# A hybrid attention and convolution layer: last input weights in K's stage buffers, a third buffer for the first Q, tiles 8 to 11 behind the gate, and a respaced convolution stage

## Chip, cores and metric

One Trainium2 chip, all 8 of its cores. A core pair works on one of the four batch entries, each core on half of its query blocks. The time is that of the slowest core in device microseconds; before the change it is 1082.31 us, the median of three runs (1080.83 to 1082.38). The kernel is written at the level of single engine instructions and semaphores, so what waits for what is stated in the code.

## What is computed

Cut to what matters; x is 4 x 4096 x 1024 in float32.

```python
xn = rms_norm(h, g_mix_norm)
q, k, v, u = split(xn @ w_in, [512, 1024, 1536])        # w_in: 1024 x 2560; 8 heads x 64
q, k = partial_rope(q), partial_rope(k)
attn = moba_attention(q, k, v)      # own 256-block causal + the 3 past blocks with the best gate q . mean(k)
a, g = split(u + b_glu, 2)
c = causal_depthwise_conv31(a * sigmoid(g)) + b_dw
conv = swish(layer_norm(c, g_ln, b_ln))
h = h + concat([attn, conv]) @ w_out
h = h + square(relu(rms_norm(h, g_mlp_norm) @ w_mlp_in)) @ w_mlp_out
return rms_norm(h, g_final)
```

## The kernel before

**Stages.** A core projects all 4096 rows of its batch entry for K and V, and its own 2048 rows for Q and the two halves "g" and "a" of the convolution's input. The rows are cut into 32 tiles of 128 (and two halo tiles), four tiles to a piece p; pieces 2c and 2c+1 serve attention chunk c of four. Chunk c has 512 query rows, eight heads, and per head 3, 7, 11 or 15 units; a unit is one exponential of up to 1024 columns. The projections of chunk c+1 run between the units of chunk c. In the last chunk the convolution stage takes their place. The output projection and the MLP follow.

**The list.** Everything ahead of the MLP stands in one list of slots. Slot 0 is the projections of chunk 0, in an order written out by hand; slot 1 begins those of chunk 1; each later slot is one attention unit with the items that ride along. Every engine walks the whole list and takes the parts of an item that are its own, in order: TensorE and VectorE an item in its own slot, ScalarE behind the exponential of the next one. So the place of an item in the list sets the order on five queues at once. SyncE issues nearly all DMAs, and waits on semaphores before it issues: what stands behind a waiting issue waits too.

**Items that the text speaks of.** `ldx j` loads row tile j into one of nine slots (SyncE), `sq` squares and sums it (ScalarE, then two small operations of GpSimd), `sc` scales it (VectorE, L963), `tr` transposes it (TensorE L635, evacuated by VectorE or ScalarE). `ldw g` loads half a group of w_in into two of eight 8 KB stage buffers, `cw` casts it (ScalarE L822, VectorE L979). The five groups in order are V, K, Q, g, a. `jp` and `job` are the two halves of a projection (L657, L662); K and Q are evacuated into a buffer kb of two slots, and `kw` writes a slot to DRAM with five DMAs. `gate`, `mx`, `sel` work out the selected blocks (gate scores at L675, evacuated at L1011); `bt` transposes the bias (evacuated at L1036), `bw` and `br` write it to DRAM and read it back, `qr` reads the queries, `ka` a head's keys. The first QK product (L601) of chunk 0 needs `ka`, `qr` and `br`. An "a" evacuation ends in a transpose into hTt (L1184); `hp` copies hTt into hTp (GpSimd, L1371), `hw` writes that to DRAM.

**Convolution stage**, in the last chunk, whose first unit has slot E0. `wt` loads half a table of taps in float32 (SyncE), `wb` casts it (GpSimd L1395), `bd` spreads it to block diagonals (VectorE L1050), `cp` and `cv` are the 16 convolution blocks (L698, L699; evacuated at L1080 into yv), `s1`, `sqy`, `s2` row sums (L1086, L1059, L1090), `mom`, `lnm`, `lnr`, `lnd`, `lnx`, `lne` the moments, `ls`, `ln`, `th`, `co` the normalisation (L1114, L1121, L1126, L1129), tanh (ScalarE L849) and product (L1136) of each of the four channel tiles. `wol` and `woc` load and cast w_out (SyncE, GpSimd L1405), `h1` loads the residual tiles, `w1` the first MLP weights. In the output projection L742 is TensorE's product, L1252 VectorE's addition, L1259 the scaling, L907 the transposing DMA of ScalarE's queue.

The attention's exponentials are L870, products L601 and L624, and a head is copied out of PSUM at L1219 and rescaled by GpSimd (`fin`, L1384).

## Time and profile before

| | |
|---|---|
| median of 3 runs | 1082.31 us |
| the profiled execution's own time | 1082.24 us |
| its span on the slowest core | 1080.7 us (cores 1073.8 to 1080.7) |
| busy: TensorE, VectorE, ScalarE, GpSimd | 1011.0, 619.9, 522.3, 151.5 us |
| mean granted TensorE clock by core | 0.985 to 0.993 |
| HBM read, written | 103.91 MB, 17.63 MB |

The busy shares are means over stages with different limits. For a change of this kind the reader needs the windows by stage, then who releases the idle engine in each. Numbers in brackets behind an instruction of a timeline are the engine's idle time ahead of it and what ended that.

### The profile page before, as it was taken

What the parts mean: (1) busy time and instruction counts of PE and PEld (TensorE: products, weight loads), DVE (VectorE), ACT (ScalarE), POOL (GpSimd) and SP (SyncE); (2) the same over time, 40 slices, a digit from 0 to 9 for tenths busy, and PEclk for the clock granted to TensorE, in tenths of its full rate; (3) what the DMA queues carried; (4) which work ended last, traced back from release to release, by engine and by line L of the source; (5) the groups of instructions that cost most, each with busy time, mean ns of one, the idle gap of its engine ahead of it and who ended that gap; (6) DMA issues with size and microseconds to landing.
All of it is one profiled execution on the core that took longest, in us unless ns stands there. A gap on an engine that the chain in (4) does not pass through costs nothing.

```text
span 1080.7 us, 17738 instructions; the slowest of 8 cores (1073.8 to 1080.7 us)
## 1 busy us (share of the span) xinstructions
PE 1011.0 (94%) x5362; PEld 475.4 (44%) x5362; DVE 619.9 (57%) x982; ACT 522.3 (48%) x697; POOL 151.5 (14%) x222
## 2 busy tenths in 40 slices
PE   3987989999999999899889999999999999999995
PEld 2443444454444454454334444444444444444442
DVE  2674446426432233699945656565656565656587
ACT  4643346566766768788983432222222222222143
POOL 2122014103210030401531200000000000000023
PEclk9998999999999999999999999999999999999999
DMA  8987344315422212634487943131313131312034
GB/s 265 315 222 217 99 118 106 117 61 142 112 73 74 51 46 59 209 101 119 115 275 163 222 89 114 38 117 40 117 40 117 39 118 39 117 40 79 1 131 181
DMA packets 71403, 126.95 MB, mean 117 GB/s; under 512 B 24048, under 2 KB 36976, under 8 KB 70768
## 3 DMA queue, kind: packets, MB, share of 16 engines
q1 hardware_dynamic: 54128, 121.57, 36.6%
q10 hardware_dynamic: 17184, 4.25, 2.8%
q8 instruction: 47, 0.77, 0.3%
q14 instruction: 44, 0.36, 0.1%
HBM read 103.91 MB, written 17.63 MB: 112 GB/s over the span
## 4 chain that ended last, share of the span: by engine, by line
PE 75%; DMA 7%; DVE 6%; issue 5%; ACT 3%; POOL 1%; SPq 1%; ACTq 0%; DVEq 0%; POOLq 0%
PE ps_JB L759 19%; PE ps_SA L778 19%; PE ps_SA L601 9%; PE ps_JB L662 9%; PE ps_OB L624 7%; PE ps_JB L657 4%; DMA sb_BIG<-sb_BIG 2%; ACT sb_BIG L870 2%; DMA sb_BIG<-x_loc 2%; PE ps_SA L742 2%; PE ps_JB L624 1%; PE ps_TB L635 1%; DVE sb_BIG L1319 1%; PE ps_SA L657 1%; PE ps_SA L662 1%
## 5 line engine op out<-in xcount | busy, mean ns | idle before, releaser
L870 ACT ACTIVATE sb_BIG<-ps_SA 128x1024 bf16<-128x1024 f32 (+1 forms) x288 | 278.3, 998 | 67.5 <-PE ps_SA L601 49.8
L778 PE MATMUL ps_SA<-sb_BIG 128*128 128x512 bf16 x1024 | 227.6, 379 | 3.6 <-DVE sb_BIG L1319 1.8
L759 PE MATMUL ps_JB<-sb_BIG 128*128 128x512 bf16 x1024 | 226.9, 379 | 1.2 <-ACT sb_BIG L915 1.2
L915 ACT ACTIVATE sb_BIG<-ps_JB 128x512 f32<-128x512 f32 x128 | 76.1, 596 | 300.3 <-PE ps_JB L759 296.8
L601 PE MATMUL ps_SA<-sb_BIG 80*128 80x512 bf16 (+3 forms) x640 | 176.8, 357 | 12.3 <-ACT sb_BIG L870 10.0
L1319 DVE TENSOR_TENSOR sb_BIG<-ps_SA,sb_BIG 128x1024 f32<-128x1024 f32 x128 | 156.5, 1224 | 53.3 <-PE ps_SA L778 53.0
L759 PEld LDWEIGHTS ps_JB<-sb_BIG 128*128 128x128 bf16 x1024 | 100.0, 98 | 122.5 <-issue 2.1
L1267 DVE TENSOR_TENSOR sb_BIG<-sb_BIG 128x512 bf16<-128x512 f32 x128 | 88.4, 692 | 114.2 <-ACT sb_BIG L915 114.0
L778 PEld LDWEIGHTS ps_SA<-sb_BIG 128*128 128x128 bf16 x1024 | 96.8, 98 | 128.9 <-issue 23.4
L662 PE MATMUL ps_JB<-sb_BIG 128*128 128x512 bf16 x544 | 135.3, 382 | 6.4 <-DVE sb_BIG L1180 3.4
L624 PE MATMUL ps_OB<-sb_BIG 128*128 128x512 bf16 (+3 forms) x512 | 133.2, 350 | 3.5 <-DVE sb_BIG L1219 3.2
L601 PEld LDWEIGHTS ps_SA<-sb_BIG 80*128 80x128 bf16 x640 | 56.2, 98 | 84.8 <-issue 50.2
L662 PEld LDWEIGHTS ps_JB<-sb_BIG 128*128 128x128 bf16 x544 | 51.8, 97 | 66.8 <-issue 10.9
L1426 POOL TENSOR_SCALAR sb_st<-sb_st 128x1 f32<-128x1 f32 x32 | 9.4, 293 | 483.7 <-ACT sb_BIG L947 427.6
L624 PEld LDWEIGHTS ps_OB<-sb_BIG 128*128 128x128 bf16 x512 | 46.8, 98 | 48.6 <-issue 9.6
L742 PE MATMUL ps_SA<-sb_BIG 128*128 128x512 bf16 x256 | 55.6, 379 | 0.6 <-DVE sb_BIG L1252 0.6
L657 PE MATMUL ps_JB<-sb_BIG 128*128 128x512 bf16 x208 | 53.9, 391 | 1.8 <-DVE sb_BIG L979 1.8
L1219 DVE COPY sb_BIG<-ps_OB 128x512 f32<-128x512 f32 x28 | 19.3, 690 | 53.6 <-PE ps_OB L624 53.6
L1349 POOL TENSOR_SCALAR sb_st<-sb_st 128x1 f32<-128x1 f32 x34 | 8.2, 242 | 273.1 <-ACT sb_BIG L811 272.0
L811 ACT ACTIVATE sb_BIG<-sb_BIG 128x1024 bf16<-128x1024 f32 x34 | 35.8, 1053 | 16.1 <-DMA sb_BIG<-x_loc 15.6
L1384 POOL TENSOR_TENSOR sb_BIG<-sb_BIG 64x512 bf16<-64x512 f32 x28 | 39.3, 1405 | 29.4 <-DMA sb_BIG<-r_scratch 22.3
L963 DVE TENSOR_SCALAR sb_BIG<-sb_BIG,sb_st 128x1024 bf16<-128x1024 f32 x34 | 28.4, 836 | 18.9 <-POOL sb_st L1351 18.9
(136 smaller groups left out, 907.8 us busy)
## 6 DMA issues: line engine op xcount, KB each, us to landing
sb_BIG<-w_m SPq DMA_DIRECT2D x32, 1024.0 KB, 5.3
sb_BIG<-x_loc SPq DMA_DIRECT2D x48, 512.0 KB, 6.1
sb_BIG<-w_in SPq DMA_DIRECT2D x10, 1024.0 KB, 13.7
y<-sb_BIG SPq DMA_DIRECT2D x15, 512.0 KB, 2.7
sb_BIG<-r_scratch SPq DMA_DIRECT2D x16, 256.0 KB, 4.4
sb_BIG<-k_scratch SPq DMA_DIRECT2D x8, 512.0 KB, 5.7
sb_BIG<-wtap SPq DMA_DIRECT2D x8, 512.0 KB, 6.3
sb_BIG<-w_out SPq DMA_DIRECT2D x8, 512.0 KB, 6.1
```

The costliest lines, as they stand in the source:

```text
L601: ins = pe.matmul(SA[wi % 2][:, col:col + w], lhsT=KA[0:80, n % 2, kt * 128:(kt + 1) * 128], rhs=QP[0:80, c % 2, h, q0:q0 + w], start=True ...
L624: ins = pe.matmul(ob[:, q0:q0 + w], lhsT=VF[:, v0:v0 + 128], rhs=PTb[:, wi % 3, col:col + w], start=(g == 0 and pi == 0), stop=(g == nu - ...
L657: ins = pe.matmul(b, lhsT=xnT[:, p % 2, k, 128 * idx:128 * (idx + 1)], rhs=WIN[:, k, 1024:1536], start=(k == 0), stop=(k == 7))
L662: ins = pe.matmul(b, lhsT=WIN[:, k, w0:w0 + 128], rhs=xnT[:, p % 2, k, :], start=(k == 0), stop=(k == 7))
L742: ins = pe.matmul(SA[i % 2][:, half * 512:(half + 1) * 512], lhsT=MIX[:, k, 128 * i:128 * (i + 1)], rhs=WO[:, k, half * 512:(half + 1) * 5 ...
L759: ins = pe.matmul(JB[ft % 2][:], lhsT=W1B[fb % 2][:, k, ft * 128:(ft + 1) * 128], rhs=HN[:, k, 512 * tc:512 * (tc + 1)], start=(k == 0), s ...
L778: ins = pe.matmul(SA[ti % 2][:, half * 512:(half + 1) * 512], lhsT=FF[:, ii % 2, ft, 128 * ti:128 * (ti + 1)], rhs=W2B[:, fb % 2, ft, half ...
L870: a_exp.on(act.activation(out=PTb[:, wi % 3, 0:w], in_=SA[wi % 2][:, 0:w], func=AF.Exp, scale=0.125))
L915: a_rl.on(act.activation(out=rl[:, ft % 2, :], in_=JB[ft % 2][:], func=AF.Relu))
L1267: v_ff.on(dve.tensor_tensor(out=FF[:, ii % 2, ft, :], in0=rl[:, ft % 2, :], in1=rl[:, ft % 2, :], op=ALU.mult))
L1319: v_acc.on(dve.tensor_tensor(out=H1[i], in0=SA[ti % 2][:], in1=H1[i], op=ALU.add))
L1384: p_fin.on(pool.tensor_tensor(out=MX[r0:r0 + 64, h // 2, 512 * c:512 * (c + 1)], in0=un[r0:r0 + 64, un_slot(n), :], in1=rbc[r0:r0 + 64, q ...
```

## The change

Five things, in one edit.

1. The last weight group ("a") is staged in the two buffers of group 1 (K), where it shared those of group 2; the first query read, into the same memory, therefore waits for all casts.
2. The first Q goes to a third kb slot, laid over the probability buffer. The write of the first K goes out after the weight loads.
3. Tiles 8 to 11 are loaded, squared, scaled and transposed later in slot 0: loads behind the weights, transposes behind the gate, with the two transpose banks swapped.
4. hTt has two buffers; the first four h writes are issued by ScalarE, the last two of them in slot 1. ScalarE's warm-up no longer waits for the identity matrix.
5. In the convolution stage the taps and w_out are loaded by casting DMAs of GpSimd's queue, without GpSimd casts, the taps into six buffers; blocks are spread over 52 slots from slot 10, not 40 from 14; `co` is halved; tanh and product of channel tiles 2 and 3 come behind the last unit, in the order (2,0), (3,0), (2,1), (3,1); TensorE starts two output tiles with the attention half of the contraction, then waits for six halves. The loads of tiles 6 to 9 of x and of the first W1 move behind them.

```diff
-        hTt = cv.get([128, 512], BF16)
+        hTt = cv.get([128, 2, 512], BF16)
-        WGRP = [(1024, (0, 1)), (512, (2, 3)), (0, (4, 5)), (2048, (6, 7)), (1536, (4, 5))]
+        WGRP = [(1024, (0, 1)), (512, (2, 3)), (0, (4, 5)), (2048, (6, 7)), (1536, (2, 3))]
-        wtb = BIG[:, off_junk // 2: off_junk // 2 + 2048].rearrange("p (k c a t) -> p k c a t", k=2, c=16, a=2)
+        wtb = [BIG[:, o // 2: o // 2 + 1024] for o in [off_junk, off_junk + 2048] + [off_QP + 2048 * i for i in range(4)]]
+        WTB = [0, 1, 2, 3, 4, 5, 0, 1]
+        kbs = [kb[:, 0], kb[:, 1], PTb.rearrange("p a t -> p (a t)")[:, 0:2048].rearrange("p (a t) -> p a t", a=4)]
...
+            ("cw", 2, 0), ("ldw", 3, 0), ("ldw", 3, 1), ("ldw", 4, 0), ("ldw", 4, 1), ("ldx", 8), job_half(0, 1, "K", 0),
+            ("kw", 0), ("ldx", 9), job_half(1, 1, "K", 0), job_half(0, 1, "K", 1),
...
+            ("cw", 2, 1), ("kw", 1), ("ldx", 10), ("ldx", 11), job_half(1, 1, "K", 3), ("cw", 3, 0), job_half(0, 1, "Q", 0),
+            job_half(1, 1, "Q", 0), ("ka", 0), ("ka", 1), job_half(0, 1, "Q", 1), job_half(1, 1, "Q", 1),
+            job_half(0, 1, "Q", 2), ("km", 0), ("cw", 3, 1), job_half(1, 1, "Q", 2), ("oh",), job_half(0, 1, "Q", 3),
+            job_half(1, 1, "Q", 3), ("kw", 2), ("cs", 2), ("gate", 0), ("qr", 0), ("cw", 4, 0), ("mx", 0, 0), ("sq", 8), job_half(0, 1, "g", 0),
+            ("cw", 4, 1), ("mx", 0, 1), ("sq", 9), job_half(1, 1, "g", 0), ("mx", 0, 2), job_half(0, 1, "a", 0),
+            ("mx", 0, 3), ("sel", 0), ("bw", 0), ("br", 0), ("sc", 8), job_half(1, 1, "a", 0), ("hp", 0), ("sq", 10), ("ldx", 12),
+            ("von", 0), job_half(0, 1, "g", 1), ("sc", 9), ("ldx", 13), job_half(1, 1, "g", 1), ("sq", 11),
+            job_half(0, 1, "a", 1), ("bt", 0), job_half(1, 1, "a", 1), ("hp", 1), ("sc", 10), ("tr", 8), job_half(0, 1, "g", 2), ("sc", 11),
+            job_half(1, 1, "g", 2), ("tr", 9), job_half(0, 1, "a", 2), ("hw", 0), job_half(1, 1, "a", 2), ("hp", 2), ("tr", 10),
+            job_half(0, 1, "g", 3), job_half(1, 1, "g", 3), ("tr", 11), ("hw", 1), job_half(0, 1, "a", 3), job_half(1, 1, "a", 3), ("hp", 3),
+            ("ldx", 14), ("cs", 3), ("ldx", 15), ("ldx", 16),
...
-        slots.append((None, [job_half(n, 2, "K", i) for i in range(2) for n in range(2)]))
+        slots.append((None, [job_half(n, 2, "K", i) for i in range(2) for n in range(2)] + [("hw", 2), ("hw", 3)]))
...
+        at(-6, ("wt", 0), ("wt", 1))
+        at(0, ("cvc",), ("ht", 0), ("ht", 1), ("bz",), ("wt", 2))
...
+        def cs(u, k):
+            return 10 + (3 * u + k) * 52 // 48
...
         for k in range(8):
-            at(64 if k < 2 else 78 + 3 * k, ("wol", k))
-            at(76 + 2 * k if k < 2 else 82 + 3 * k, ("woc", k))
+            at(66 + 4 * k, ("wol", k))
...
+        for ct, half in CO[4:]:
+            at(120, ("th", ct, half))
+        for ct, half in CO[4:]:
+            at(120, ("co", ct, half))
+        at(119, ("h1", 10), ("h1", 11))
+        at(120, ("h1", 6), ("h1", 7), ("w1", 0), ("h1", 8), ("h1", 9), ("w1", 1))
...
+        def kb_slot(g):
+            return 2 if g == 2 else g % 2
...
+        def write_h(eng, n):
+            c, ct = divmod(n, 4)
+            eng.wait_ge(p_hp.h, n + 1)
+            d_ht[n % 2].on(eng.dma_start(out=h_s[ct, :, c], in_=hTp[:, n % 2, :]), 16)
...
-            pe.wait_ge(p_wo.h, 8)
-            pe.wait_ge(v_cv.h, 4)
+            pe.wait_ge(d_wo.h, 128)
...
-            outproj(0)
-            outproj(1)
+            outproj(0, range(4))
+            outproj(1, range(4))
+            pe.wait_ge(v_cv.h, 6)
+            outproj(0, range(4, 8))
+            outproj(1, range(4, 8))
...
-            act.wait_ge(d_ident.h, 16)
-            act.activation(out=warm[:], in_=ident[:, 0:1], func=AF.Square)
+            act.wait_ge(p_const.h, 1)
+            act.activation(out=warm[:], in_=ones1[:], func=AF.Square)
...
+                elif kind == "wt":
                     k = item[1]
-                    own_done(p_wb)
-                    pool.wait_ge(d_wt[k % 2].h, 16 * (k // 2 + 1))
                     if k == 0:
                         pool.wait_ge(a_sq.h, NT)
                         pool.wait_ge(v_sel.h, 28)
-                    if k >= 2:
-                        pool.wait_ge(v_bd.h, k - 1)
-                    p_wb.on(pool.tensor_copy(out=wtb[:, k % 2], in_=wtap[:, k % 2]))
+                    if k == 2:
+                        pool.wait_ge(t_qk.h, head_end[23])
+                    if k >= 6:
+                        pool.wait_ge(v_bd.h, k - 5)
+                    d_wt[WTB[k]].on(pool.dma_start(out=wtb[WTB[k]], in_=wtap_d[k // 2, :, 1024 * (k % 2):1024 * (k % 2) + 1024]), 16)
...
-                elif kind == "woc":
+                elif kind == "wol":
                     k = item[1]
-                    own_done(p_wo)
-                    pool.wait_ge(d_wo[k % 2].h, 16 * (k // 2 + 1))
                     pool.wait_ge(t_cv.h, 16)
-                    p_wo.on(pool.tensor_copy(out=WO[:, k, :], in_=wo_stg[:, k % 2, :]))
+                    d_wo.on(pool.dma_start(out=WO[:, k, :], in_=w_out_v[:, k, :]), 16)
...
-                        sp.wait_ge(a_wc.h, 10 + 2 * hf)
-                        sp.wait_ge(v_wc.h, 10 + 2 * hf)
+                        sp.wait_ge(a_wc.h, 6 + 2 * hf)
+                        sp.wait_ge(v_wc.h, 6 + 2 * hf)
...
                     if c == 0:
-                        sp.wait_ge(a_wc.h, 8)
-                        sp.wait_ge(v_wc.h, 8)
+                        sp.wait_ge(a_wc.h, 20)
+                        sp.wait_ge(v_wc.h, 20)
```

## Rows read from the trace of the kernel before

**Rows 1.** Windows: length, busy (count) by engine, granted clock, DMA share, GB/s.

```profile
23.40:65.30 41.90, 41.11 (x253) 21.14 (x251) 29.55 (x92) 24.20 (x40) 5.24 (x12) 1.00 0.96 304
65.30:85.80 20.50, 17.46 (x88) 8.19 (x89) 12.80 (x34) 8.20 (x12) 5.62 (x11) 0.92 0.76 178
85.80:109.60 23.80, 17.65 (x106) 8.99 (x105) 11.73 (x29) 10.13 (x15) 5.42 (x12) 0.86 0.72 227
...
427.00:439.20 12.20, 11.51 (x54) 4.12 (x52) 5.24 (x8) 12.04 (x14) 2.34 (x2) 1.00 0.87 279
439.20:492.10 52.90, 46.04 (x436) 25.43 (x436) 47.63 (x61) 39.37 (x40) 11.80 (x10) 0.97 0.41 113
492.10:566.30 74.20, 66.66 (x308) 26.63 (x306) 57.12 (x43) 68.30 (x73) 27.01 (x13) 0.95 0.60 185
566.30:635.00 68.70, 67.42 (x312) 30.28 (x312) 40.46 (x50) 26.43 (x44) 13.96 (x32) 1.00 0.85 184
```

**Rows 2.** Chain of waits, 40 to 125 us: start, duration, what.

```profile
53.13 12.50 DMA sb_BIG<-x_loc
...
93.46 8.54 DMA sb_BIG<-x_loc
```

**Rows 3.** Timeline of TensorE, 50 to 140 us.

```profile
68.34 5.30 PE L662 MATMUL ps_SA<-sb_BIG 128*128 128x512 bf16 x16 [3.09 <-ACT sb_BIG L822]
...
85.82 0.54 PE L601 MATMUL ps_SA<-sb_BIG 80*128 80x512 bf16 x2
...
92.45 3.49 PE L662 MATMUL ps_JB<-sb_BIG 128*128 128x512 bf16 x8 [3.01 <-DVE sb_BIG L1151]
...
105.63 0.74 PE L635 MATMUL ps_TB<-sb_ident,sb_BIG 128*128 128x128 bf16 x8 [2.27 <-DVE sb_BIG L963]
```

**Rows 4.** Timeline of VectorE, 44 to 96 us.

```profile
62.77 0.69 DVE L1011 TENSOR_TENSOR sb_BIG<-ps_TB,sb_BIG 128x512 f32<-128x512 f32 x1
...
69.20 0.75 DVE L963 TENSOR_SCALAR sb_BIG<-sb_BIG,sb_st 128x1024 bf16<-128x1024 f32 x1
...
73.97 0.42 DVE L1036 COPY sb_BIG<-ps_TB 128x512 bf16<-128x512 bf16 x1 [1.52 <-PE ps_TB L683]
...
89.47 0.71 DVE L1184 STREAM_TRANSPOSE sb_BIG<-sb_BIG 128x512 bf16<-128x512 bf16 x1 [5.41 <-POOL sb_BIG L1371]
```

**Rows 5.** Timeline of ScalarE at the start.

```profile
6.51 1.28 ACT L863 ACT_TABLE_LOAD   x1 [6.51 <-DMA sb_ident<-ident]
...
19.70 1.34 ACT L822 ACTIVATE sb_BIG<-sb_BIG,sb_vecs 128x512 bf16<-128x512 f32 x2 [1.72 <-DMA sb_BIG<-w_in]
```

**Rows 6.** Timeline of SyncE's queue: the bias out and back.

```profile
74.48 0.35 SPq L1490 DMA_DIRECT2D b_scratch<-sb_BIG  x1
...
80.89 0.32 SPq L1494 DMA_DIRECT2D sb_BIG<-b_scratch  x1
```

**Rows 7.** DMA issues, 35 to 85 us: size of one, median us to landing.

```profile
sb_BIG<-b_scratch SPq DMA_DIRECT2D x1, 128.0 KB, 3.2
```

**Rows 8.** Timeline of VectorE, 425 to 500 us: block diagonals.

```profile
447.59 4.88 DVE L1050 COPY sb_BIG<-sb_BIG 32x1024 bf16<-32x1024 bf16 x4 [2.98 <-POOL sb_BIG L1395]
...
475.32 1.70 DVE L1050 COPY sb_BIG<-sb_BIG 32x1024 bf16<-32x1024 bf16 x4
```

**Rows 9.** Timeline of TensorE, 436 to 505 us.

```profile
440.06 0.60 PE L601 MATMUL ps_SA<-sb_BIG 80*128 80x512 bf16 x2
...
449.46 0.60 PE L601 MATMUL ps_SA<-sb_BIG 80*128 80x512 bf16 x2
453.35 0.19 PE L698 MATMUL ps_JB<-sb_BIG 128*128 128x64 bf16 x1 [3.29 <-DVE sb_BIG L1080]
```

**Rows 10.** Timeline of ScalarE, 436 to 568 us.

```profile
521.21 1.05 ACT L849 ACTIVATE sb_BIG<-sb_BIG 128x1024 f32<-128x1024 f32 x1
...
557.07 8.67 ACT L870 ACTIVATE sb_BIG<-ps_SA 128x1024 bf16<-128x1024 f32 x9 [0.42 <-PE ps_SA L601]
```

**Rows 11.** Waits, 566 to 700 us: in total, times, longest.

```profile
DVE sb_BIG L1259 <- DMA sb_BIG<-sb_BIG: 6.9, 4, 2.3
```

More of the change, by code:

```diff
@@ L272, in build_program @@
         v_u, v_hm, v_hT, v_hal, a_hg = sem("v_u"), sem("v_hm"), sem("v_hT"), sem("v_hal"), sem("a_hg")
-        d_kb = [sem("d_kb%d" % i) for i in range(2)]
+        d_kb = [sem("d_kb%d" % i) for i in range(3)]
         d_ht = [sem("d_ht%d" % i) for i in range(2)]
@@ L571, in build_program, with kb_uses, wait_kb @@
         WORDER = "VKQga"
+        def kb_slot(g):
+            return 2 if g == 2 else g % 2
+        def kb_uses(g):
+            return sum(1 for i in range(g) if kb_slot(i) == kb_slot(g))
+        def wait_kb(eng, g):
+            eng.wait_ge(d_kb[kb_slot(g)].h, 80 * (kb_uses(g) + 1))
         def kb_wait(eng, p, kind):
             g = kbg_no[(p, kind)]
-            if g >= 2:
-                eng.wait_ge(d_kb[g % 2].h, 80 * (g // 2))
-                if KBG[g - 2][1] == "Q":
-                    eng.wait_ge(t_gate.h, KBG[g - 2][0] // 2 + 1)
-            return g % 2
+            if kb_uses(g) > 0:
+                last = max(i for i in range(g) if kb_slot(i) == kb_slot(g))
+                wait_kb(eng, last)
+                if KBG[last][1] == "Q":
+                    eng.wait_ge(t_gate.h, KBG[last][0] // 2 + 1)
+            return kb_slot(g)
+        def write_h(eng, n):
+            c, ct = divmod(n, 4)
+            eng.wait_ge(p_hp.h, n + 1)
+            d_ht[n % 2].on(eng.dma_start(out=h_s[ct, :, c], in_=hTp[:, n % 2, :]), 16)
         ITEMS = [(fb, tc) for fb in range(8) for tc in range(4)]
@@ L834, in piece @@
                         slot = kb_wait(act, p, "Q")
-                        a_ev.on(act.activation(out=kb[:, slot, idx, :], in_=b, func=AF.Copy))
+                        a_ev.on(act.activation(out=kbs[slot][:, idx, :], in_=b, func=AF.Copy))
                     elif jk == "g":
@@ L1154, in job_evac @@
                     if jk == "Q":
-                        v_rot.on(dve.tensor_tensor(out=kb[:, slot, 0, :], in0=t1, in1=t2, op=ALU.add))
+                        v_rot.on(dve.tensor_tensor(out=kbs[slot][:, 0, :], in0=t1, in1=t2, op=ALU.add))
                     else:
@@ L1181, in job_evac @@
                     wait_read(dve, item)
-                    if n >= 1:
-                        dve.wait_ge(p_hp.h, n)
-                    v_hT.on(dve.transpose(out=hTt, in_=hTb))
+                    if n >= 2:
+                        dve.wait_ge(p_hp.h, n - 1)
+                    v_hT.on(dve.transpose(out=hTt[:, n % 2, :], in_=hTb))
                 elif jk == "h":
```

183 lines of the change are left out of this document (74 added, 109 removed).

## The prediction, made before the changed kernel ran

> **What bounds the kernel now.** I read the windows by stage first [rows 1]. From 635 us on the MLP is bound by TensorE, and the change doesn't reach it. Three stretches lose time. In the 44.3 us from 65.3 to 109.6 TensorE is busy 35.1 us, so it is idle 9.2, and the granted clock of 0.92 and 0.86 costs another 20.5 x 0.08 + 23.8 x 0.14 = 5.0. From 439.2 to 492.1 VectorE is busy 47.6 of 52.9 us and ScalarE only 39.4. From 492.1 to 566.3 ScalarE is busy 68.3 of 74.2. Each slot of the last attention chunk is one exponential; with the 12.2 us ahead of them these two stretches hold its 120 slots: 139.3 us.
>
> The chain of waits says who sets the first stretch: loads of row tiles of x, twice [rows 2]. The timeline of TensorE gives its three stops: 3.09 us before the "a" projections, for a cast of ScalarE that stood behind the square of tile 10; 3.01 us for the K evacuation; 2.27 us for tile 15 [rows 3]. Ahead of the second one VectorE had waited 5.41 us in L1184, for the single hTt to be emptied by GpSimd [rows 4], which waited in turn for an h write that SyncE had issued late. After each stop the matmuls run at the 1.2 GHz level: 16 take 5.30 us at 68.34, eight 3.49 us at 92.45, both behind 3 us of idleness.
>
> **The change, part by part.** The sums are against the profiled execution: span 1080.7, its own time 1082.24, 0.07 below the median of the three runs, 1082.31. The 1.5 us around the span stay.
>
> *Start.* The warm-up no longer waits for ident, so the 1.28 us table load runs ahead of it and the first square can start up to that much earlier. But the second half of V's weights is cast at 19.70, after 1.72 us of waiting for its own DMA [rows 5], and that doesn't move. Bounds 0 and 1.3; I take 0.6.
>
> *Up to the attention.* Ahead of the last weight group there are no more loads of tiles 8 and 9 and no first K write, 1.5 MB, at the 304 GB/s of the saturated stage [rows 1] about 5 us. Group 4 doesn't wait for the cast of group 2, as it has K's stage buffers, and its second cast on ScalarE has the square of tile 8, loaded right behind the weights, ahead of it and not that of tile 10. The 3.09 goes, but isn't all won: VectorE is late next. It evacuates the gate at 62.77 and the bias at 73.97, 11.2 us later, after 1.52 of waiting for TensorE and some 0.4 more [rows 4]. Then it has a pair of casts more in between and one more scaling; the scaling takes 0.75 and the pair, with as many columns, about that: 11.2 - 1.9 + 1.5 = 10.8. From about 62.1 (the start's 0.6 earlier) it reaches the bias at 72.9. The bias goes by SyncE to DRAM at 74.48 and back at 80.89 [rows 6], landing 3.2 later [rows 7], at 84.1: this trip moves 1.1 earlier, to 83.0. TensorE, which now has the transposes of tiles 8 to 11 behind the gate, stops there, as I follow the order of the list, for the second casts (0.7), the selection (0.7), the bias bank (0.6), tile 10's scaling and bank (1.3), and reaches the first QK at about 84.5, against 85.82 [rows 3]: 1.3 earlier, with 1.5 of room on the bias.
>
> SyncE: the query read now stands ahead of the bias write and waits for the Q write to land and for the last casts; queued behind it are the bias write, its read, and tiles 12 to 16. In return the first four h writes leave that queue for ScalarE's, which is busy 10.1 of 23.8 us there [rows 1], so they are hidden.
>
> *First chunk.* With the h writes on ScalarE and two hTt, VectorE's 5.41 goes, with it TensorE's 3.01 and half of the slow 3.49. Tile 15's load was issued at 93.46, behind the h writes, and took 8.54 [rows 2]; now it can go out right after the bias read, some 10 us earlier, and its 2.27 and the slow matmuls behind it go. Sum for the stretch: 14.2 lost now, less the stops that I see left, 0.7 + 0.7 + 0.6 + 1.3, 0.9 for the first exponential and 0.5 before the gate = 4.7: 9.5, with the start 10.1. I take **8.5**, since small stops may draw some slow clock too. Bounds 3 (first QK waits for the bias until 88) and 13.
>
> *Convolution stage.* The taps and w_out come by casting DMAs of GpSimd's queue, and sixteen GpSimd casts go. The convolution is spread over 52 slots instead of 40 and begins at slot 10 instead of 14. So VectorE's 47.6 us of work in that stretch, of which the row sums of the last channel tile fall behind it, meets some 54 us: it no longer sets the pace. One L1050 took 4.88 us where another took 1.70 [rows 8], because GpSimd was rescaling heads; that meeting remains and costs perhaps 1 us of bank wait instead of 3.29 [rows 9]. A slot then costs what it cost where VectorE wasn't late: nine from 440.06 to 449.46 with convolution, 1.044 us each [rows 9]. Without convolution ScalarE sets it: nine exponentials in 8.67 us, 0.96 each [rows 10]. Slots 0 to 9: 9.6. Slots 10 to 61: 52 x 1.044 + 2 of stops = 56.3. Slots 62 to 119: 58 x 0.96 = 55.7, four tanh of 1.05 that stay = 4.2, and an estimated 2 for moments and clock = 61.9. Sum 127.8, against 139.3: **11.5**. Bounds: 5, if the first part keeps half of what its present slot costs above 1.04; 16, if nothing but the exponentials counts.
>
> Four tanh and four half "co" (1.1 us each, estimated from VectorE's full ones) move behind the last exponential. TensorE covers them with 16 matmuls of two output tiles, 3.5 us; two tanh (2.1), a head copy and two half "co" just fit. Without that cover they would cost 3.
>
> *After the attention.* Tiles 6 to 9 of x and the first W1, 4 MB, now load behind the last "co", at 304 GB/s 14 us of DMA, into a stretch where the queues are 0.85 busy [rows 1] and VectorE already waits 6.9 us for the transposing DMAs [rows 11]. The first 14 us there are half empty. I charge **1.5**; bounds 0 and 7.
>
> Sum: 1082.2 - 8.5 - 11.5 + 1.5 = 1063.7.
>
> **A rule that speaks against it.** The 4.88 us of L1050 against 1.70 [rows 8] show that VectorE's copies and GpSimd hinder each other. The Trainium skill has it ("SBUF — State Buffer", section "Who interferes with whom") that the two hold one port pair exclusively, and (section "SBUF: two separate sides") that a DMA issued by GpSimd starves for descriptors meanwhile, 3.1 us instead of 0.62. By the row the change only takes GpSimd work away, 1063.7; by the rule sixteen loads would be 2.5 us late each, 40 us in all, spread ahead of their due times, and cost something only as in rival 4.
>
> **Rivals.**
> 1. *The bias trip becomes the gate.* The query read waits for the Q write in a full queue and keeps the bias write behind it; first QK at 88: 3.5 idle and 1.7 of slow clock. 1068.9. For it: only 1.5 us of room. Against: VectorE frees the bias no earlier than 72.9 anyway, and the query read is then due. Chance 0.18.
> 2. *The crowd behind the attention.* x and W1 delay the transposes: 7 instead of 1.5, 1069.2. For it: the 6.9 us [rows 11]. Against: nearly all of these waits were hidden from TensorE. Chance 0.14.
> 3. *VectorE still paces the convolution*, 5 instead of 11.5: 1070.2. Chance 0.12.
> 4. *Slower: GpSimd's loads are late.* This trace has no DMA of GpSimd's. Its price lies between 0 and the longest delay in which GpSimd had a part, 4.88 [rows 8]. TensorE waits for all eight pieces of w_out before its first output matmul; they are issued from slot 66, with 54 slots or 55 us to go and some 5 of rescaling among them: 6.2 us each is hidden. 8 x price must exceed 50 + 18.5, at 8.6 us each, to make the kernel slower; at 10 us it takes 1063.7 + 30 = 1094. That is twice the longest row: 0.03.
> 5. *Little is won anywhere*, three of these together, 1079 to 1084: 0.03.
> My forecast, with 1056 to 1068 as its own range, holds 0.50.
>
> **How the numbers follow.** The range may leave out 2 in 10: from 1055 (both gains 4 better) to 1073 (rival 3, with half of rival 1). Within 0.2%, 2.2 us, a measurement of this kernel can't tell a change from none: faster 0.95 (all but rival 4 and part of 5), same 0.02, slower 0.03.
>
> **What the changed profile would show.** Right: no stop over 1.5 us at the "a" projections; L1184 without a wait; first QK between 83 and 86; tile 15 without a stop; the last chunk in 124 to 131 us, with VectorE under 90% busy between first and last convolution block; output matmuls right behind the last product. Wrong: QK waiting for the bias read; TensorE waiting for w_out; L1259 waiting well over 7 us, with stops of L742; slots with convolution still above 1.2 us.

## The result, and the profile after

The changed kernel takes 1088.4 us (median of 19 runs), the kernel before 1082.7 (also 19) beside it on the same chip; the ratio is 1.004, 95% interval 1.0025 to 1.0055. Three of the one's and two of the other's runs fell into a slower state of the chip, which the medians include and the ratio leaves out. The changed kernel is slower, by 0.4% or some 4.3 us. The forecast of 1063.7 was wrong in size and in sign. The profiled execution took 1084.6 us, its span is 1083.0; the slowest core is core 6, where it was core 7 before.

The windows by stage of the changed kernel, with the columns of [rows 1]; the cuts are at the first QK, 12.2 us ahead of the first convolution matmul, at the first and last of these, and at the start and end of the output projection:

```profile
23.40:65.30 41.90, 40.28 (x237) 19.73 (x235) 27.93 (x92) 22.87 (x40) 5.32 (x10) 1.00 0.96 299
65.30:87.60 22.30, 18.50 (x103) 8.67 (x102) 17.89 (x39) 8.76 (x13) 9.97 (x17) 0.92 0.69 184
87.60:109.60 22.00, 19.61 (x133) 10.65 (x134) 11.24 (x30) 12.54 (x18) 3.94 (x8) 1.00 0.86 273
...
420.60:432.80 12.20, 7.27 (x31) 2.43 (x32) 4.32 (x9) 8.45 (x9) 0.54 (x1) 0.99 1.06 230
432.80:486.50 53.70, 53.70 (x487) 30.15 (x488) 47.20 (x61) 48.41 (x49) 5.58 (x5) 0.97 0.27 69
486.50:555.00 68.50, 62.22 (x282) 24.91 (x279) 53.01 (x42) 60.02 (x63) 17.87 (x13) 0.93 0.44 108
555.00:625.00 70.00, 57.90 (x258) 25.38 (x258) 38.10 (x45) 24.05 (x40) 10.72 (x29) 0.90 0.86 212
```

Three rows show where things went. The stretch before the convolution has TensorE busy 7.3 of 12.2 us with the DMA engines full. The convolution itself now keeps TensorE busy for all of its 53.7 us, where it was busy 46.0 of 52.9 [rows 1]; it is spread over more slots, so it isn't shorter by itself. And the output projection, which took 55 us in the kernel before, takes 70, at a granted clock of 0.90.

One core against another misleads here, since the cores of one execution differ by several us. So I took six instants from the timeline of TensorE on each of the eight cores, and the median over the cores of the distances between them. A "job" is a projection matmul group; MLP is the stage behind the output projection. This table is used for every run below:

| us, median of 8 cores | first QK (lowest to highest) | first QK to last projection job | last job to first convolution matmul | convolution | to the output projection | projection to MLP (lowest to highest) | MLP to end |
|---|---|---|---|---|---|---|---|
| before | 85.1 (83.0 to 86.0) | 326.4 | 22.8 | 51.8 | 75.4 | 55.3 (55.2 to 56.4) | 459.2 |
| after | 86.8 (86.0 to 89.7) | 321.9 | 21.7 | 53.8 | 67.4 | 68.8 (66.2 to 69.9) | 458.9 |

Up to the last job the change wins 1.9 us (411.0 to 409.1), from there to the output projection 7.0 (150.1 to 143.1, taken per core), and behind the attention it loses 13.5. No core of the changed kernel has under 66.2 us in that last stretch and no core of the kernel before has over 56.4. The sum is +4.6. That it comes so near to the measured +4.3 is in part chance: it is made of medians over the cores of one execution each, and in these two executions the slowest core's span grew by only 2.3 (1080.7 to 1083.0) and the median core's by 3.5 (1076.9 to 1080.4).

**The first QK.** The chain of waits of the changed kernel (start, duration, what):

```profile
73.32 3.33 DMA q_scratch<-sb_BIG
76.83 0.64 SPq L1511
77.57 5.25 DMA b_scratch<-sb_BIG
82.88 4.29 DMA sb_BIG<-b_scratch
87.60 0.54 PE ps_SA L620 x2
```

And its timeline of TensorE over 50 to 140 us, some of the pieces that stand behind a stop (the idle time is in brackets):

```profile
64.80 3.61 PE L681 MATMUL ps_SA<-sb_BIG 128*128 128x512 bf16 x16 [0.37 <-DVE sb_BIG L1005]
...
76.98 0.61 PE L654 MATMUL ps_OB<-sb_ident,sb_BIG 128*128 128x128 bf16 x8 [2.07 <-DVE sb_BIG L996]
87.60 0.54 PE L620 MATMUL ps_SA<-sb_BIG 80*128 80x512 bf16 x2 [0.99 <-DMA sb_BIG<-b_scratch]
...
102.05 0.61 PE L654 MATMUL ps_TB<-sb_ident,sb_BIG 128*128 128x128 bf16 x8 [0.91 <-DVE sb_BIG L989]
```

The stops of 3.09, 3.01 and 2.27 [rows 3] are gone, as forecast. But the first QK comes later than before, not earlier. On core 6 it waits 0.99 us for the bias. VectorE began to move the bias out of PSUM at 72.01, as its timeline shows; SyncE issued the write 5.6 us after that:

```profile
72.01 0.42 DVE L1060 COPY sb_BIG<-ps_TB 128x512 bf16<-128x512 bf16 x1
```

In front of the write (77.57 in the chain) stands the read of the queries, L1511, which waits for the Q write to land.

The bias is only part of it. TensorE waits for it on three of the eight cores (2.47 us on core 3, 1.75 on core 4, 0.99 on core 6); on the other five it doesn't, and the first QK still begins at 86.0 to 87.3. What all eight have is a stop of 2.1 us before the transposes at 76.98 above, for VectorE to copy an earlier transposed tile out of the PSUM bank (L996).

**Before the convolution.** The chain and the waits of TensorE (in total, times, longest) around the last chunk's start:

```profile
421.49 10.15 DMA sb_BIG<-h_scratch
...
431.80 0.73 DVE sb_BIG L1088
...
432.77 0.21 PE ps_JB L717
```

```profile
PE ps_JB L717 <- DVE sb_BIG L1088: 4.9, 1, 4.9
```

The load of the gated channels took 10.15 us beside up to four loads of tap tables by GpSimd, and on all eight cores TensorE waits before the first convolution matmul, 1.7 to 4.9 us. GpSimd's queue, which is new, holds 37.9% of the DMA engines' time in 412 to 440 us:

```profile
q0 software_dynamic: 864, 1.57, 37.9%
q1 hardware_dynamic: 1161, 2.71, 36.3%
```

**Behind the attention.** TensorE, then VectorE, then SyncE's queue. A piece of the queue that holds several issues runs from the first to the last, with the waits between them inside; a single issue of a load takes 0.3 to 0.8 us here:

```profile
554.98 34.73 PE L762 MATMUL ps_SA<-sb_BIG 128*128 128x512 bf16 x160
601.81 23.30 PE L762 MATMUL ps_SA<-sb_BIG 128*128 128x512 bf16 x96 [12.10 <-DVE sb_BIG L1278]
```

```profile
577.15 0.75 DVE L1285 TENSOR_SCALAR sb_BIG<-sb_BIG,sb_st 128x1024 bf16<-128x1024 f32 x1 [3.30 <-DMA sb_BIG<-sb_BIG]
...
596.91 0.75 DVE L1285 TENSOR_SCALAR sb_BIG<-sb_BIG,sb_st 128x1024 bf16<-128x1024 f32 x1 [12.70 <-DMA sb_BIG<-sb_BIG]
```

```profile
557.30 2.92 SPq L1585 DMA_DIRECT2D sb_BIG<-x_loc  x4
560.31 0.69 SPq L1576 DMA_DIRECT2D sb_BIG<-w_m  x1
561.10 1.05 SPq L1585 DMA_DIRECT2D sb_BIG<-x_loc  x2
562.24 0.48 SPq L1576 DMA_DIRECT2D sb_BIG<-w_m  x1
565.17 0.67 SPq L1605 DMA_DIRECT2D r_scratch<-sb_rc  x1
576.93 1.10 SPq L1612 DMA_DIRECT2D sb_BIG<-r_scratch  x2
578.13 3.89 SPq L1585 DMA_DIRECT2D sb_BIG<-x_loc  x4
582.54 22.73 SPq L1576 DMA_DIRECT2D sb_BIG<-w_m  x2
```

Read from top to bottom: 5 MB go out in 5 us (x tiles 10 and 11, which went out at this point before as well, and the 4 MB that the change moved here). The write of the last reciprocals (8 KB, 565.17) stands behind them, and SyncE waits until 576.93 before it may spread them. In the kernel before this wait was 1.1 us. By then VectorE's additions, on which the loads of x tiles 12 to 15 wait, are so far on that these four are all released, and their 2 MB and the first 1 MB of W2 (582.54) go out as a second burst of 3 MB; the second half of W2 waits 21.9 us for ScalarE (L914) and goes out behind the stop. A transposing DMA issued in the middle of this burst, at 579.39, needs 17.43 us in the chain of waits:

```profile
579.39 17.43 DMA sb_BIG<-sb_BIG
```

The three buffers hn, in which the scaled tiles wait for their transpose, are full, VectorE waits 12.70 us to scale the next tile and stands ahead of its own additions, both pairs of PSUM banks stay full, and TensorE stops for 12.10. This stop is there on all eight cores, with 8.4 to 12.1 us in its longest piece. VectorE's scaling (L1285) waits 17.2 us in all, where it was 6.9 [rows 11]. In the kernel before x tiles 12 to 15 went out over 10.7 us, each as its tile's turn came.

### The profile page after: what moved, and what is told of

It reads as the page before. It is cut to its first block, busy times and chain, and to the rows that moved or that the text cites. A ratio compares the mean times of both kernels' runs of the same rounds, so it can differ in the third digit from the quotient of the medians.

```text
span 1083.0 us, 17670 instructions; the slowest of 8 cores (1075.4 to 1083.0 us)
## 1 busy us (share of the span) xinstructions
PE 1009.4 (93%) x5362; PEld 475.4 (44%) x5362; DVE 619.5 (57%) x986; ACT 522.6 (48%) x697; POOL 140.8 (13%) x222
## 4 chain that ended last, share of the span: by engine, by line
PE 76%; SPq 6%; DMA 5%; issue 4%; DVE 3%; ACT 3%; POOL 1%; ACTq 0%; DVEq 0%; POOLq 0%
PE ps_JB L780 19%; PE ps_SA L799 19%; PE ps_SA L620 10%; PE ps_JB L681 8%; PE ps_OB L643 8%; PE ps_SA L762 4%; PE ps_JB L676 4%; ACT sb_BIG L896 3%; SPq L1459 2%; DMA sb_BIG<-sb_BIG 2%; PE ps_JB L643 1%; SPq L1469 1%; DMA sb_BIG<-h_scratch 1%; DVE sb_BIG L1345 1%; PE ps_TB L654 1%
## 5 line engine op out<-in xcount | busy, mean ns | idle before, releaser
L1345 DVE TENSOR_TENSOR sb_BIG<-ps_SA,sb_BIG 128x1024 f32<-128x1024 f32 x128 | 156.5, 1224 | 53.6 <-PE ps_SA L799 53.4
L799 PEld LDWEIGHTS ps_SA<-sb_BIG 128*128 128x128 bf16 x1024 | 96.8, 98 | 128.9 <-issue 23.4
L643 PE MATMUL ps_OB<-sb_BIG 128*128 128x512 bf16 (+3 forms) x512 | 135.5, 355 | 3.8 <-DVE sb_BIG L1245 3.1
L620 PEld LDWEIGHTS ps_SA<-sb_BIG 80*128 80x128 bf16 x640 | 56.7, 99 | 80.1 <-issue 46.3
L762 PE MATMUL ps_SA<-sb_BIG 128*128 128x512 bf16 x256 | 58.0, 390 | 12.1 <-DVE sb_BIG L1278 12.1
L762 PEld LDWEIGHTS ps_SA<-sb_BIG 128*128 128x128 bf16 x256 | 25.3, 100 | 44.8 <-issue 17.1
L835 ACT ACTIVATE sb_BIG<-sb_BIG 128x1024 bf16<-128x1024 f32 x34 | 35.7, 1051 | 11.2 <-DMA sb_BIG<-x_loc 10.3
```

The lines of the kernel that those rows point to most:

```text
L620: ins = pe.matmul(SA[wi % 2][:, col:col + w], lhsT=KA[0:80, n % 2, kt * 128:(kt + 1) * 128], rhs=QP[0:80, c % 2, h, q0:q0 + w], start=True ...
L643: ins = pe.matmul(ob[:, q0:q0 + w], lhsT=VF[:, v0:v0 + 128], rhs=PTb[:, wi % 3, col:col + w], start=(g == 0 and pi == 0), stop=(g == nu - ...
L762: ins = pe.matmul(SA[i % 2][:, half * 512:(half + 1) * 512], lhsT=MIX[:, k, 128 * i:128 * (i + 1)], rhs=WO[:, k, half * 512:(half + 1) * 5 ...
L799: ins = pe.matmul(SA[ti % 2][:, half * 512:(half + 1) * 512], lhsT=FF[:, ii % 2, ft, 128 * ti:128 * (ti + 1)], rhs=W2B[:, fb % 2, ft, half ...
L1345: v_acc.on(dve.tensor_tensor(out=H1[i], in0=SA[ti % 2][:], in1=H1[i], op=ALU.add))
```

## The experiments

Times are medians; ratios are to the kernel before, which ran beside each. Ranges behind them are 95% intervals. The columns of the profile's table for all of them:

| us, median of 8 cores | first QK | to last job | to convolution (lowest to highest) | convolution | to projection | projection to MLP (lowest to highest) |
|---|---|---|---|---|---|---|
| tail back | 85.8 | 322.1 | 22.2 (20.4 to 24.6) | 54.0 | 70.1 | 55.3 (55.2 to 56.3) |
| only the loads late | 86.8 | 322.9 | 22.2 (20.4 to 24.4) | 53.6 | 72.8 | 69.8 (63.7 to 72.9) |
| paced | 87.3 | 322.4 | 22.4 (20.5 to 23.4) | 53.6 | 67.0 | 79.3 (75.4 to 83.9) |
| start only | 87.2 | 322.1 | 22.8 (22.7 to 23.9) | 52.2 | 75.0 | 55.5 (55.3 to 56.2) |
| bias first | 85.3 | 326.2 | 22.6 (20.1 to 24.0) | 53.8 | 71.7 | 55.4 (55.2 to 55.8) |
| taps later | 86.0 | 321.8 | 18.7 (18.5 to 19.6) | 52.2 | 71.4 | 55.4 (55.2 to 56.5) |
| W1 alone late | 86.3 | 323.2 | 22.0 (20.4 to 23.5) | 53.7 | 72.3 | 56.7 (55.3 to 64.2) |
| bias first, taps later | 85.7 | 326.1 | 19.1 (18.7 to 19.5) | 52.3 | 72.7 | 55.3 (55.3 to 56.1) |
| taps later, tail late | 85.6 | 322.1 | 18.9 (18.6 to 19.4) | 52.2 | 66.6 | 69.3 (66.8 to 72.2) |
| reciprocals first | 86.0 | 322.4 | 19.1 (18.7 to 19.4) | 52.3 | 68.0 | 81.2 (69.5 to 84.9) |
| second burst spread | 86.2 | 323.0 | 19.0 (18.5 to 19.4) | 52.3 | 67.2 | 61.1 (60.1 to 64.2) |
| x held | 85.8 | 324.3 | 18.8 (18.6 to 19.1) | 52.3 | 69.8 | 55.3 (55.2 to 59.7) |

**1. The tail back.** The changed kernel with the last tanh, their products and the 4 MB of loads in slots again:

```diff
-        CO = [(0, 0), (0, 1), (1, 0), (1, 1), (2, 0), (3, 0), (2, 1), (3, 1)]
+        CO = [(0, 0), (0, 1), (1, 0), (1, 1), (2, 0), (2, 1), (3, 0), (3, 1)]
...
+            at((90, 97, 106, 114)[ct], ("th", ct, 0))
+            at((91, 98, 107, 115)[ct], ("th", ct, 1))
...
-        at(120, ("h1", 6), ("h1", 7), ("w1", 0), ("h1", 8), ("h1", 9), ("w1", 1))
+        at(110, ("h1", 6), ("h1", 7), ("w1", 0))
+        at(118, ("h1", 8), ("h1", 9), ("w1", 1))
```

> The changed kernel with one part undone: the last two channel groups' tanh and combining multiplies stand in the slots of the last chunk again (slots 106 to 117), and the loads of x tiles 6 to 9 and of the first W1 pair follow them there (slots 110 and 118) instead of standing behind the last slot. Theory (crowd): the 12.1 us stop of TensorE at 601.8 and the slower clock behind it come from 5 MB of loads that now start together at the end of the attention. With them back inside, the stop goes, the output projection takes about 56 us from its start to the first MLP product, as before; the attention ends about 3 to 4 us later (four tanh of 0.97 on ScalarE). Sum: 1088.4 - 14 + 3.5 = about 1077 to 1079. Rival (tanh and split): the four tanh behind the last exp cost it; the same number. Rival (elsewhere: start or convolution stage): the time stays near 1088.

1079.9 us, ratio 0.9967 (0.9951 to 0.9984). From the projection's start to the MLP it is 55.2 to 56.3 us on every core, and the stretch ahead of it is 2.7 longer. So without the late tail the change is a small gain, and the tail turned it into a loss.

**2. The loads alone late.** As 1, with tanh and products in the slots but the loads behind the last slot, in the changed kernel's order.

> As the run with the tail back, but the loads alone stay behind the last slot: the tanh and the combining multiplies are inside the attention, x tiles 6 to 9 and W1 start behind its end, in the changed kernel's order. Theory (crowd): the stop of about 12 us is there again, so 10 to 14 us slower than the run with the loads inside: about 1088 to 1092. Rival (tanh and split behind the last exp cost the time): as fast as the run with the tail back, about 1078.

1092.4 us, ratio 1.0080 (1.0061 to 1.0098), 12.5 us over run 1, from which it differs in the place of these loads alone. The stop is back. So it is the loads, not the tanh or the split of the first two output tiles.

**3. Paced.** The changed kernel with the reciprocals' write first and then the loads one by one, x tiles 10 and 11 among them:

```diff
             write_rc(7)
             spread_rc(7)
 
-            for i in range(12, 16):
-                sp.wait_ge(v_h1.h, i - 8)
+            sp.wait_ge(v_cv.h, 8)
+            for i in range(6, 16):
+                if i >= 8:
+                    sp.wait_ge(v_h1.h, i - 6 if i < 12 else i - 8 + 2)
                 load_h1(i)
+                if i in (8, 10):
+                    stage_w1(0, i // 2 - 4)
```

> The changed kernel with its tanh and combining multiplies behind the last slot as they are, but SyncE's order changed: the last reciprocals' write and spread first, then x tiles 6 to 15 one by one, each waiting for the addition of a tile 4 to 6 before it, with the two halves of W1 between. Same bytes, same start of the projection. Theory (crowd): the reciprocals' write lands in 1 to 2 us instead of 11.6, no transposing DMA takes over 10 us, VectorE's scale waits under 3 us, TensorE has no stop, and 56 us pass from the projection's start to the MLP, 14 fewer than the changed kernel's 70: about 1074 to 1077, faster than both kernels. Rival (the total of bytes in this stretch is too large, in whatever order): 1084 or more. Rival (tanh and split): about 1086.

1100.9 us, ratio 1.0142 (1.0118 to 1.0166): my theory failed here. The reciprocals' write did land in 1.4 us, but the projection takes 79.3 us, and instead of one stop there are six. Its waits of TensorE in 555 to 645 us:

```profile
PE ps_SA L760 <- DVE sb_BIG L1276: 21.1, 6, 7.3
```

In the changed kernel no transpose is issued in the first 12 us behind the attention (the first one goes out at 567.24). Pacing moved the loads out of these 12 us and beside the transposes, where a transpose took 18.2 us in the median.

**4. The start alone.** The kernel before with the changed first stage (weight groups' buffers, third K/Q buffer, two transpose buffers, new first list); the rest as in the kernel before.

> The kernel before with the first stage's part of the change alone (last weight group in K's stage buffers, third buffer for the first Q, two transpose buffers, the new first list); convolution stage and everything behind it as before. Prediction's term: 8.5 us less, of which the trace of the changed kernel shows 6.9 at the halo's jobs: 1082.5 - 7 = about 1075 to 1076, and everything behind it only shifted. Rival: an earlier first chunk gives nothing because a later load or engine takes it back: 1080 to 1083.

1082.1 us, ratio 0.9977 (0.9962 to 0.9992): 2.5 us won, not 7 or 8.5. The first QK comes at 85.7 to 91.4 us; on core 3 TensorE stands still for the bias, and on cores 5 and 7 as well (3.39 and 4.61 us):

```profile
91.38 0.90 PE L620 MATMUL ps_SA<-sb_BIG 80*128 80x512 bf16 x2 [4.91 <-DMA sb_BIG<-b_scratch]
```

**5. The bias first.** Run 1 with SyncE's order changed:

```diff
-("kw", 2), ("cs", 2), ("gate", 0), ("qr", 0), ..., ("sel", 0), ("bw", 0), ("br", 0),
+("kw", 2), ("bw", 0), ("cs", 2), ("qr", 0), ("br", 0), ("gate", 0), ..., ("sel", 0),
```

> The run with the tail back, with one order changed on SyncE's queue: the write of the gate's bias stands ahead of the read of the first queries instead of behind it. In the run with the tail back the first attention matmul comes at 85.6 to 88.0 us over the cores; in the start-only run at 85.7 to 91.4, and on its core 3 TensorE sat idle 4.91 us for the read of the bias, which was written at 79.75 though it stood ready at 73.3. Theory (the bias waits behind the queries' read): the write is issued near 76.5 instead of 79, its read follows 5.5 us later, and the first attention matmul comes at 84 to 86 on all cores, with 1 to 3 us less up to the last job of the chunks on the late cores; about 1077 to 1079 in all against 1079.9. Rival (the k or q path or TensorE's own work sets the first matmul): no core starts earlier, same time as the run with the tail back.

1079.8 us, ratio 0.9986 (0.9972 to 1.0001). The first QK comes earlier, as forecast (85.7 at the latest, where it was 88.0), and the time behind it is 4.1 us longer. Nothing is won. SyncE's queue on core 7 of this run:

```profile
71.77 0.48 SPq L1513 DMA_DIRECT2D b_scratch<-sb_BIG  x1
...
76.98 0.56 SPq L1517 DMA_DIRECT2D sb_BIG<-b_scratch  x1
77.63 1.32 SPq L1467 DMA_DIRECT2D sb_BIG<-x_loc  x3
...
80.12 14.04 SPq L1467 DMA_DIRECT2D sb_BIG<-x_loc  x3
```

The late bias had held back the x tiles behind it. Now three of them go out from 77.63 on and two more by 82.0, 2.5 MB. The piece of 14.04 us isn't issuing: its third tile waits 11.8 us for VectorE's scaling to free a slot:

```profile
SPq L1465 <- DVE sb_BIG L987: 11.8, 1, 11.8
```

What is late beside the early loads is an h write on ScalarE's queue. GpSimd, ScalarE and TensorE of the same core:

```profile
88.22 1.16 POOL L1395 COPY sb_BIG<-sb_BIG 128x256 bf16<-128x256 bf16 x2 [7.05 <-DMA h_scratch<-sb_BIG]
```

```profile
89.88 0.81 ACT L894 ACTIVATE sb_BIG<-ps_SA 128x768 bf16<-128x768 f32 x1 [2.63 <-POOL sb_BIG L1395]
```

```profile
90.83 0.90 PE L618 MATMUL ps_SA<-sb_BIG 80*128 80x512 bf16 x2 [2.36 <-ACT sb_BIG L894]
```

GpSimd's copy of the fourth "a" tile waits 7.05 us for the second h write to land. ScalarE has to issue the write of that copy before its next exponential, so the exponential is late, and TensorE, which needs the PSUM pair that it reads, stops 2.36 us; the granted clock in 90 to 100 us is 0.68. All eight cores show it: the copy begins at 86.8 to 90.3 us, where it began at 82.9 to 85.1 in run 1, and TensorE waits 2.8 to 4.9 us for these first exponentials, where it was 0.9. So, as these traces read, it is the change's own move of the h writes to ScalarE's queue that makes early x tiles costly; no run moves them back to test it.

**6. The taps later.** Run 1 with GpSimd's loads of the tap tables spread over the slots:

```diff
-        at(0, ("cvc",), ("ht", 0), ("ht", 1), ("bz",), ("wt", 2))
-        at(2, ("wt", 3))
+        at(0, ("cvc",), ("ht", 0), ("ht", 1), ("bz",))
+        at(8, ("wt", 2))
+        at(12, ("wt", 3))
```

(and tables 4 to 7 at slots 18, 22, 26, 30 instead of 7, 9, 10, 13)

> The run with the tail back, with GpSimd's loads of tap tables 2 to 7 issued at slots 8, 12, 18, 22, 26, 30 of the last chunk instead of 0, 2, 7, 9, 10, 13. In the changed kernel the load of the gated channels took 10.15 us beside them and TensorE sat idle 4.90 us before the first convolution matmul. From the last job's last matmul to the first convolution matmul it takes 20.4 to 24.6 us over the cores of the runs so far. Theory (tap loads crowd that load): the load takes under 6 us and the gap is 20.4 to 21 on every core, 1.5 us less in the median: about 1078 to 1079. Rival (the load is slow by its own descriptors, or VectorE's copies set the gap): the gap keeps its 21 to 24.

1069.7 us (4 runs), ratio 0.9885 (0.9865 to 0.9906): the fastest of all, 12.4 us under the kernel before by the ratio. The gap is 18.5 to 19.6 on every core and the convolution 52.2. DMA issues on the slowest core of this run, 418 to 430 us (KB each, median to landing):

```profile
sb_BIG<-h_scratch SPq DMA_DIRECT2D x2, 576.0 KB, 6.1
```

In the changed kernel the same two, in 421 to 432 us:

```profile
sb_BIG<-h_scratch SPq DMA_DIRECT2D x2, 576.0 KB, 10.5
```

Over the eight cores the medians of the two loads are 5.8 to 7.1 us here and 7.9 to 10.5 in the changed kernel.

I had expected 1.5 us of this edit; the table shows 3.5 in the gap and 1.8 in the convolution, of which 1.3 is lost again behind it (70.1 to 71.4). By the ratios it is 8.9 against run 1 (0.9967 to 0.9885). Part of the rest is that the cores lie closer together: over all executions that the ratios count, the slowest core's time is 7.0 us above the median core's span in run 1 and 4.5 here. The median core itself gains 6.8 (1071.7 to 1064.9), and of that some 3 us stay unexplained.

**7. W1 alone late.** Run 1 with 2 of the 4 MB behind the last slot.

> The run with the tail back, with one size changed: of the 4 MB that the changed kernel loads behind the attention, only the two 1 MB halves of W1 stand behind the last slot; x tiles 6 to 9 stay inside. From the projection's start to the MLP it took 55.3 us with nothing late and 63.7 to 72.9 (median 69.8) with 4 MB late. Theory A (the DMA engines have no time left in this stretch, so each late megabyte costs about the same): 2 MB give 60 to 64 us, and about 1085 to 1087 in all. Theory B (a burst: only what delays the reciprocals' write counts, and 1 MB less in the queue ahead of it is enough): 55 to 58 us, 1080 to 1082. Theory C (order of the x tiles alone): 55.3 us.

1083.6 us, ratio 1.0012 (0.9995 to 1.0029). The cores fall apart: six take 55.3 to 57.2 us, two 63.0 and 64.2. On the six no transpose took over 10.3 us and no core's TensorE waited over 1.5 us for the adders; on the two the longest transposes took 15.7 and 17.5 us and TensorE waited 5.4 and 7.1. So half of the bytes costs next to nothing or more than half of the loss, depending on whether a transpose gets caught. That fits neither A nor B as written: it looks like a threshold in one transpose's time, not a price per megabyte.

**8. Bias first and taps later.**

> The run with the tail back plus both small edits (bias write ahead of the queries' read; tap loads later). If both theories hold, the first attention matmul comes at 84 to 86 us, the gap ahead of the convolution is 20.4 to 21 us and the time is about 1076 to 1078, faster than the kernel before by 0.5%. If neither holds: 1080.

1074.2 us, ratio 0.9935 (0.9915 to 0.9956), slower than run 6. From the first QK to the last job the bias first costs 4.3 us here too (326.1 against 321.8), twice seen now.

**9. The taps later, the tail late.** The changed kernel with nothing but the taps' slots of run 6.

> The changed kernel with its tail as it is (4 MB behind the attention) and the tap loads at the later slots. It tests whether the two losses add. The tail cost 12.5 us between the two runs that differ in the loads alone (1092.4 and 1079.9), the tap loads cost 10.3 us (1079.9 to 1069.7). If they are independent: gap 18.6 us and convolution 52.2 us on every core, 66 to 70 us from the projection's start to the MLP, 1069.7 + 9 to 12 = about 1078 to 1082. If the tail's loss feeds on when the attention ends or on GpSimd's queue, the tail is under 62 us and the time under 1075.

1081.7 us, ratio 0.9990 (0.9969 to 1.0011). Both losses are seen apart from each other: 69.3 us in the tail beside the short gap. By the ratios the later taps are worth 5.4 us here and 8.9 between runs 1 and 6; the intervals are too wide to tell these apart. From the last job to the projection it is 137.5 us, 12.6 under the kernel before.

**10. The reciprocals first.** Run 9 with SyncE's write and spread of the last reciprocals ahead of the late loads and of x tiles 10 and 11, which follow unpaced.

> As the run with the tail late and the taps later, with one order changed: SyncE issues the last reciprocals' write and spread first and then all the late loads, without pacing, behind them. Theory (total and overlap with the transposes decide, as the paced run's 75 to 84 us say): the loads start some 14 us later and lie wholly beside the transposes; 72 to 82 us from the projection's start to the MLP, 4 to 12 us slower than its twin. Rival (the 11 us that the reciprocals' write spends behind the loads is the cause): under 62 us and 5 us or more faster than its twin.

1092.9 us, ratio 1.0107 (1.0070 to 1.0144); 81.2 us in the tail. The 11 us that the reciprocals wait behind the loads aren't what costs by themselves: letting them go first moves all the loads beside the transposes, which is worse.

**11. The second burst spread.** Run 9 with x tiles 12 to 15 and W2 waiting for later additions:

```diff
             for i in range(12, 16):
-                sp.wait_ge(v_h1.h, i - 8)
+                sp.wait_ge(v_h1.h, i - 4)
                 load_h1(i)
+            sp.wait_ge(v_h1.h, 12)
```

> As the run with the tail late and the taps later, with the second burst spread: x tiles 12 to 15 wait for the addition of the tile four before them (eight before, they waited for it in the twin) and W2 for the twelfth. Same bytes, same first burst. Theory (the second burst, 4 MB behind the spread within 5 us, is what made the transposes take 15 to 17 us): no transposing DMA over 10 us, no stop of 12 us, 57 to 62 us from the projection's start to the MLP, 5 to 10 us faster than its twin. Rival (the DMA engines have no free time left in this stretch, so the loss is the same wherever the bytes stand): 66 to 70 us and the twin's time.

1075.9 us, ratio 0.9931 (0.9903 to 0.9958), 6 us faster than its twin; 61.1 us in the tail, with the same bytes and the same first burst. The rival is out. (The text before the run counts the second burst as 4 MB; with W2's second half held back by ScalarE it is 3.) Median landing of a transposing DMA between 566 and 600 us, one row each from the kernel before, run 9, run 10 and this one:

```profile
sb_BIG<-sb_BIG ACTq DMA_TRANSPOSE x6, 6.2
```

```profile
sb_BIG<-sb_BIG ACTq DMA_TRANSPOSE x6, 7.5
```

```profile
sb_BIG<-sb_BIG ACTq DMA_TRANSPOSE x4, 24.2
```

```profile
sb_BIG<-sb_BIG ACTq DMA_TRANSPOSE x9, 5.7
```

With three hn buffers and a tile every 3.45 us a transpose may, by estimate, take about 3 x 3.45 = 10 us before TensorE notices; run 7 agrees. The median of run 9 is under that; its stop of 13.7 us comes from single ones caught in the burst, of which the longest took 19.0. In run 10 even the median is over it. Some 5.8 us of tail remain here over run 1: single transposes still take up to 14.7 us, and TensorE stops for up to 5.4.

**12. The x tiles held.** Run 8 with SyncE holding x tile 14 and all behind it until the first QK has ended.

> The run with the tail back, the taps later and the bias write first, with one wait more: SyncE holds x tile 14 and what stands behind it until the first attention matmul has ended. With the bias first, the three x tiles behind its read were issued at 77.6 instead of 82.4 us and the next three blocked the queue for 14.0 us instead of 7.0, the second head's keys came at 94.3 instead of 92.2 and the clock stood at 0.68 in 90 to 100; from the first attention matmul to the last job it took 326 us instead of 322. Theory (the x tiles released early took it back): 322 us again with the first matmul at 84 to 86, about 1068 to 1070. Rival (holding them makes tiles 14 to 16 late): 324 us or more, 1072 or more.

1072.7 us, ratio 0.9919 (0.9900 to 0.9939). 324.3 us from the first QK to the last job, from 322.3 to 326.6 over the cores: about half of what the bias first had cost is back, half isn't. TensorE's waits for the first exponentials are 1.2 to 3.9 us over the cores, between those of run 5 (2.8 to 4.9) and of run 1 (0.9). The 14.0 us that the text before this run calls a blocked queue are the wait for a slot of run 5. The theory is half borne out; earlier bias isn't worth anything here, in three versions.

## Why the prediction was wrong

- **The start's old stops (right).** The 3.09, 3.01 and 2.27 went; VectorE evacuated the bias at 72.01, forecast 72.9; the transposing L1210 has no wait for GpSimd's copy.
- **The bias trip (wrong, rival 1).** "This trip moves 1.1 earlier, to 83.0." It landed at 87.2, since the query read ahead of it on SyncE waits for the Q write. The text named that order and then took the old trip's times all the same. Rival 1 had the mechanism and the place, and 88 us are near the 87.6 of this core, but its 3.5 us of idle time were 0.99 here, 1.75 and 2.47 on two other cores and nothing on five. Its 0.18 was too little for the mechanism: the argument against it, that the query read would be due by then, was 5 us off (72.01 against 77.57).
- **The start's term (8.5, measured 1.9).** Run 4 has it at 2.5 alone. The old stops went on every core, but I had summed what core 7 lost, the slowest of its execution. Its three stops make 8.4 us, where the median core has 7.1, and its granted clock over 65.3 to 110 us is 0.89, where six of the eight cores have 0.92 to 0.96. Core for core, one execution each, the change wins 8.4 us up to the last job on core 7 and 6.0 on core 0, which was like it, and between -1.4 and 4.1 on the other six. The second part of the miss is new stops: "reaches the first QK at about 84.5" was 86.0 to 87.3 on the cores that never waited for the bias, with 2.1 us before the transposes of which I had charged 1.3 ("tile 10's scaling and bank"). And an earlier bias would not have helped: runs 5, 8 and 12.
- **The convolution stage (11.5, measured 7.0).** The mechanism was right: VectorE is busy 47.2 of 53.7 us, under the 90% that I named, TensorE all of it, and run 9 shows 12.6 won with the taps out of the way. What I left out is TensorE waiting for the gated channels, 4.9 us on core 6 and 1.7 or more on all, crowded by loads that GpSimd now issues at once. I had asked whether GpSimd's loads would be late, not whom they make late.
- **Behind the attention (charged 1.5, measured 13.5; the step that failed and decided the sign).** "I charge **1.5**; bounds 0 and 7." Rival 2 had the mechanism, "x and W1 delay the transposes", at 7 and a chance of 0.14. Three things were missing. The loads don't only add 14 us of DMA time: they hold the reciprocals' write, which holds SyncE, which turns the paced x tiles into a second burst (run 11: spreading it takes the stretch from 69.3 to 61.1). The wait of VectorE for one transpose isn't a cost by the microsecond: it is free up to some 10 us and then stops TensorE (run 7). And around such a stop the granted clock is at the 1.2 GHz level: 0.50 over 593 to 606 us, 0.90 as a mean over the 70 us. "The first 14 us there are half empty" was right, and with the loads out of them the loss is larger (runs 3 and 10). The bound of 7 came from the waits as they stood, which says nothing of a stretch 0.85 busy to which 4 MB are added.
- **Tanh and products behind the last exponential (right).** TensorE's output matmuls follow the last product at once (554.98), and the attention is 2.7 us shorter for it (67.4 against 70.1).
- **The last chunk in 124 to 131 us: missed.** Core against core, 150.3 and 145.9 us from the last job to the projection, it is 4.4 shorter; taken from the forecast's 139.3, that is some 134.9.
- **GpSimd's port.** The changed kernel has one L1074 of 4.39 us beside others of 1.70: the Trainium skill's rule ("SBUF — State Buffer", section "Who interferes with whom") agrees with that, as before the change. Starvation of GpSimd's descriptors (same page, "SBUF: two separate sides") set nothing here: no engine waited for the taps or for w_out.

What crowded the two loads and the transposes is, as far as the rows show, the 16 DMA engines, which all queues share: their busy share was 1.06 ahead of the convolution. The Trainium skill says so in "DMA: Bandwidth & Descriptors", section "Issuing engines are not separate DMA queues": DMAs of any engine run on the same 16 and interleave. The rows agree: 6.1 us for the gated channels with the taps later, 10.5 beside them.
